# q and k brought into their transposed form by DMA instead of TensorE, in a decoder block on eight cores

### Which function is being tuned?

```python
h = _rmsnorm(x, g_mix_pre)
proj = jnp.einsum('bsd,de->bse', h, w_in) + b_in
u_pool, q, k, v, gates = jnp.split(proj, IN_SPLITS, axis=-1)
y_pool = _multiscale_pool(u_pool, w_pool, pool_scale)
q = _partial_rotary(q.reshape(B, S, 8, 64), cos, sin)      # 16 of 64 columns turn
k = _partial_rotary(k.reshape(B, S, 2, 64), cos, sin)
y_attn = _sliding_window_sink_attention(q, k, v, attn_sinks)   # scores * 64 ** -0.5
g_pool, g_attn = split(sigmoid(gates))
merged = g_pool * (y_pool @ w_branch_pool) + g_attn * (y_attn @ w_branch_attn)
x = x + _rmsnorm(merged @ w_out, g_mix_post)
h2 = _rmsnorm(x, g_mlp_pre)
x = x + _rmsnorm(square(relu(h2 @ w_up)) @ w_down, g_mlp_post)
```

### What does the change do?

For tiles 2 to 7 TensorE no longer transposes q and k and ScalarE no longer copies them out. SyncE stores each block's qkb to HBM (`q_d`, `k_d`) and reads it back with two transposing DMAs, into qT and kT. The factor -0.125 is now put into the q columns of the weights and of the bias, by two VectorE instructions while tile 0 is in the attention stage, once tile 1 is projected. Tiles 0 and 1 keep the transposes of TensorE. The square, root and norm of the look-ahead tile's fourth block move from the end of a turn into the next one, behind the square and the gain of the post-norm of the last block, and SyncE's store and transposing load of it move with them. At the start `bug` and `sink8` are loaded from ScalarE's queue, the bias of q, k, v is loaded ahead of the fourth block of x, `g_mix_pre` and `b_qkv` come from the host as 128 equal rows, and VectorE halves `bug` after the first two blocks of q, k, v instead of before them.

```diff
@@ -75,11 +75,11 @@
     w_up = din("w_up", [32, 128, 1024])
     w_down = din("w_down", [32, 128, 1024])
-    b_qkv = din("b_qkv", [1, 768])
+    b_qkv = din("b_qkv", [128, 768])
     b_ug = din("b_ug", [128, 20])
     pool_scale = din("pool_scale", [128, 4])
     attn_sinks = din("attn_sinks", [1, 8])
-    g_mix_pre = din("g_mix_pre", [1, D])
+    g_mix_pre = din("g_mix_pre", [128, D])
     g_mix_post = din("g_mix_post", [1, D])
@@ -93,6 +93,8 @@
     h2_d = scratch("h2_d", [TOK_PER_CORE, D], BF16)
     x1_d = scratch("x1_d", [TOK_PER_CORE, D], F32)
+    q_d = scratch("q_d", [TOK_PER_CORE, 512], BF16)
+    k_d = scratch("k_d", [TOK_PER_CORE, 128], BF16)
@@ -339,6 +342,18 @@
             sp.dma_start_transpose(out=hT[:, s, :, b * 128:(b + 1) * 128], in_=h_d[rows(n, b), :]).then_inc(
                 *inc("ht%d" % (s * 4 + b), n, b, by=16))
+
+        def store_qk(n, b):
+            sp.wait_ge(*ge("rope", n, b, 3))
+            sp.wait_ge(*ge("qkvp", n, b, 2))
+            sp.dma_start(out=q_d[rows(n, b), :], in_=qkb[:, b % 2, 0:512]).then_inc(*inc("qs%d" % (b % 2), n, b, "q", by=16))
+            sp.dma_start(out=k_d[rows(n, b), :], in_=qkb[:, b % 2, 512:640]).then_inc(*inc("qs%d" % (b % 2), n, b, by=16))
+
+        def qk_back(n, b):
+            sp.wait_ge(*ge("qs%d" % (b % 2), n, b))
+            sp.wait_ge(*ge("s_mm", n - 1, 2 * b + 1, 1))
+            sp.dma_start_transpose(out=qT[:, b, :, :], in_=q_d[rows(n, b), :]).then_inc(*inc("qt%d" % b, n, "q", by=16))
+            sp.dma_start_transpose(out=kT[:, key_columns((n % 4) * 4 + b)], in_=k_d[rows(n, b), :]).then_inc(*inc("qt%d" % b, n, by=16))
@@ -379,12 +394,11 @@
         load_x(0, 0)
-        const(gpre[:], g_mix_pre.partition_broadcast(128), "c_gpre")
-        for b in range(1, 4):
-            load_x(0, b)
-        const(bqkv[:], b_qkv.partition_broadcast(128), "c_qkv")
-        const(bug[:], b_ug, "c_bug")
-        const(sink8[:], attn_sinks.partition_broadcast(128), "c_sink")
+        const(gpre[:], g_mix_pre, "c_gpre")
+        load_x(0, 1)
+        load_x(0, 2)
+        const(bqkv[:], b_qkv, "c_qkv")
+        load_x(0, 3)
         const(pscale[:], pool_scale, "c_small", "pscale")
@@ -398,6 +412,8 @@
         const(gpre2[:], g_mlp_pre.partition_broadcast(128), "c_gains")
         for t in range(-1, NT):
+            if 1 <= t < LAST:
+                store_qk(t + 1, 3)
             if t >= 1:
@@ -407,8 +423,8 @@
                 if t == LAST:
                     store_h2(t - 1, 2)
-                if t + 2 < NT:
-                    norm_out(t + 2, 3)
+                if t < LAST:
+                    qk_back(t + 1, 3)
             if t == 0:
@@ -416,12 +432,13 @@
                     norm_back(2, b)
                 load_res(0, 1)
-            if 0 < t and t + 2 < NT:
-                norm_back(t + 2, 3)
             if t >= 1:
                 store_h2(t - 1, 3)
                 if t < LAST:
                     load_res(t, 1)
+            if 0 < t and t + 2 < NT:
+                norm_out(t + 2, 3)
+                norm_back(t + 2, 3)
             if t == LAST - 1:
@@ -444,6 +461,8 @@
                     load_dn(c)
             for b in range(1, 4):
+                if 0 <= t < LAST - 1:
+                    store_qk(t + 2, b - 1)
                 if 0 <= t < LAST - 1 and b >= 2:
@@ -453,6 +472,8 @@
                 if 0 <= t and t + 3 < NT:
                     norm_out(t + 3, b - 1)
+                if 0 <= t < LAST - 1:
+                    qk_back(t + 2, b - 1)
                 if t == LAST:
@@ -520,6 +541,8 @@
                 take(f + 1, "qkvp", n, b, 2)
                 pe.wait_ge(*(ge("hTc", n, b) if n < 2 else ge("ht%d" % (n % 3 * 4 + b), n, b)))
+                if (n, b) == (2, 0):
+                    pe.wait_ge(*ge("wsc", 0))
             for k in ks:
@@ -573,7 +596,7 @@
             take(5, "ex", a, hs, 3)
             s = ps
-            pe.wait_ge(*ge("qkev", a, tb, 1))
+            pe.wait_ge(*(ge("qkev", a, tb, 1) if a < 2 else ge("qt%d" % tb, a)))
             for g2 in range(2):
@@ -693,7 +716,7 @@
                     if fo < 7:
                         fuse(fo + 1)
-                if 0 < a < NT and fo == 0:
+                if a == 1 and fo == 0:
                     qk_transposes(a, 3)
@@ -712,8 +735,6 @@
                     prob_transposes(a, 7)
                 if n < NT:
-                    if t >= 0 and b > 0:
-                        qk_transposes(n, b - 1)
                     pool_in(n, b)
@@ -847,6 +868,9 @@
             sc.activation(out=tab[:], in_=angt, func=AF.Sin).then_inc(*inc("c_act", name))
+        with nc.allow_non_contiguous_dma(reason="small constant load"):
+            sc.dma_start(out=bug[:], in_=b_ug).then_inc(*inc("c_bug", "", by=16))
+            sc.dma_start(out=sink8[:], in_=attn_sinks.partition_broadcast(128)).then_inc(*inc("c_sink", "", by=16))
         sc.wait_ge(*ge("c_pool", "mhalf"))
@@ -913,6 +938,8 @@
                     gate(t, fo, 0)
                     gate(t, fo, 1)
+                if 0 < t <= NT - 3 and fo == 1:
+                    pre_square(t + 2, 3)
             if t < 0:
@@ -921,13 +948,9 @@
                     post_square(t, b - 1)
                 if n < NT:
-                    if t >= 0 and b > 0:
-                        qk_evict(n, b - 1)
                     if 0 <= t < NT - 3 and b < 3:
                         pre_square(t + 3, b)
                     pool_in(n, b)
-                    if 0 <= t < NT - 3 and b == 3:
-                        pre_square(t + 3, b)
                 if a == 0 and b == 1:
@@ -990,6 +1013,8 @@
             if n == 0 and b == 0:
                 ve.wait_ge(*ge("c_qkv", ""))
+            if (n, b) == (2, 0):
+                ve.wait_ge(*ge("wsc", 1))
             if n >= 2:
@@ -997,7 +1022,7 @@
                 before = divmod(n * 4 + b - 2, 4)
                 ve.wait_ge(*ge("rope", *before, 3))
-                ve.wait_ge(*ge("qk_tr", *before))
+                ve.wait_ge(*(ge("qk_tr", *before) if before[0] < 2 else ge("qs%d" % (b % 2), *before)))
             heads = pair(f)[:, 0:640].rearrange("p (h d) -> p h d", h=10)
@@ -1121,10 +1146,10 @@
                                    op0=ALU.min, op1=ALU.mult))
         after(ve.reciprocal(out=invc[:], in_=invc[:]))
+        qkv(0, 0)
+        qkv(0, 1)
         ve.wait_ge(*ge("c_bug", ""))
         same("c_dve", "consts", as_=after(ve.tensor_scalar(out=bug[:, 4:20], in0=bug[:, 4:20], scalar1=0.5, scalar2=None, op0=ALU.mult)))
-        qkv(0, 0)
-        qkv(0, 1)
         qkv(0, 2)
@@ -1164,7 +1189,7 @@
                     mlp_norm(t - 1, 2)
                     residual(t - 1, 3)
-                if fo == 1 and 0 < t <= NT - 3:
+                if fo == 3 and 0 < t <= NT - 3:
                     norm(t + 2, 3)
@@ -1183,6 +1208,11 @@
                 if t < 0 and b < 2:
                     norm(2, b)
+                if t < 0 and b == 0:
+                    ve.wait_ge(*ge("qkv_mm", 1, 3))
+                    ve.tensor_scalar(out=wqkv[:, :, 0:512], in0=wqkv[:, :, 0:512], scalar1=-0.125, scalar2=None, op0=ALU.mult).then_inc(*inc("wsc", 0))
+                    ve.wait_ge(*ge("qkvp", 1, 3, 2))
+                    ve.tensor_scalar(out=bqkv[:, 0:512], in0=bqkv[:, 0:512], scalar1=-0.125, scalar2=None, op0=ALU.mult).then_inc(*inc("wsc", 1))
                 if 0 <= t < LAST and b > 0:
@@ -1250,7 +1280,8 @@
             po.wait_ge(*ge("rope", n, b, 2))
             if n > 0 or b >= 2:
-                po.wait_ge(*ge("qk_tr", *divmod(n * 4 + b - 2, 4)))
+                before = divmod(n * 4 + b - 2, 4)
+                po.wait_ge(*(ge("qk_tr", *before) if before[0] < 2 else ge("qs%d" % (b % 2), *before)))
             po.tensor_tensor(out=qkb[:, q, :].rearrange("p (h d) -> p h d", h=10)[:, :, 0:16], in0=ra, in1=rb,
@@ -1355,6 +1386,8 @@
                 if t >= 0 and fo > 0:
                     merge(t, fo - 1)
+                if 0 < t <= NT - 3 and fo == 2:
+                    root(PRE, t + 2, 3, "presq", EPS)
                 if t == 0 and fo in SQUARES_2:
@@ -1388,7 +1421,7 @@
                 if n < NT and t >= 0:
                     rope(n, b)
-                if 0 <= t < NT - 3:
+                if 0 <= t < NT - 3 and b < 3:
                     root(PRE, t + 3, b, "presq", EPS)
```

More of the change, by code:

```diff
@@ L31 @@
     "presq", "hTc", "u", "qkev", "gp", "ga", "ex", "yat", "fused", "postsq", "x1sq", "relu", "ffsq", "c_act",
-    "h", "qkvp", "cp", "sk", "nm", "ptm", "rec", "y_last", "t12", "mixn", "x1", "h2", "diff", "act", "ffn", "c_dve",
+    "h", "qkvp", "cp", "sk", "nm", "ptm", "rec", "y_last", "t12", "mixn", "x1", "h2", "diff", "wsc", "act", "ffn", "c_dve",
     "rs", "win", "halo", "pn", "merged", "rope", "y", "c_pool")
@@ L225, in build_once @@
     dma_events += ["xl0", "xl1", "xl2", "xl3", "hst0", "hst1", "rl0", "rl1", "rl2", "rl3", "xs0", "xs1", "xs2", "xs3", "hs0", "hs1", "xb0", "xb1", "xb2", "ys0", "ys1", "ys2"]
+    dma_events += ["qs0", "qs1", "qt0", "qt1", "qt2", "qt3"]
```

(4 more changed lines are left out.)

### What did one profiled run look like?

The page is one execution under the profiler, slowest core; times in us unless marked ns, Lnnn a source line. Parts: engine busy times, 40 slices in busy tenths (PEclk is TensorE's granted clock), DMA queues, the critical chain, the costliest instruction groups (busy, mean ns, idle before and its releaser), DMA issues.

```text
span 1602.4 us, 25213 instructions; the slowest of 8 cores (1595.9 to 1602.4 us)
## 1 busy us (share of the span) xinstructions
PE 1556.0 (97%) x7928; PEld 717.1 (45%) x7928; DVE 697.2 (44%) x1097; ACT 548.1 (34%) x1336; POOL 549.0 (34%) x697
## 2 busy tenths in 40 slices
PE   3899999999999999999999999999999999999998
PEld 2444444444444444444444444444444444444443
DVE  4566858576766657545123032042141240330421
ACT  3665545454545445334123022031131130220320
POOL 3756767677676746310110110200201201102001
PEclk9999999999999999999999999999999999999999
DMA  9765857576766635587130130120120301201101
GB/s 203 144 144 106 218 99 211 106 207 109 191 126 178 112 107 131 149 292 228 42 105 1 53 79 1 71 62 10 70 53 27 100 6 53 79 1 66 40 1 66
DMA packets 103152, 162.22 MB, mean 101 GB/s; under 512 B 64112, under 2 KB 64112, under 8 KB 102128
## 3 DMA queue, kind: packets, MB, share of 16 engines
q1 hardware_dynamic: 100128, 132.81, 28.2%
q0 software_dynamic: 2896, 27.79, 11.1%
HBM read 125.45 MB, written 65.01 MB: 119 GB/s over the span
## 4 chain that ended last, share of the span: by engine, by line
PE 91%; DVE 2%; issue 2%; DMA 2%; POOL 1%; ACT 1%; SPq 0%; DVEq 0%; POOLq 0%; ACTq 0%
PE ps L737 14%; PE pb L620 11%; PE pt L737 7%; PE pa L758 7%; PE pa L757 7%; PE pv L737 7%; PE pb L757 6%; PE pb L758 6%; PE pa L635 6%; PE pa L649 3%; PE pb L525 3%; PE pa L650 3%; PE ps L555 3%; DMA bug<-b_ug 2%; PE pb L526 2%
## 5 line engine op out<-in xcount | busy, mean ns | idle before, releaser
L1235 POOL TENSOR_SCALAR stats<-stats 128x1 f32<-128x1 f32 x127 | 30.0, 236 | 791.5 <-ACT tmp L967 690.2
L1204 DVE TENSOR_TENSOR act<-rl 128x512 bf16<-128x512 f32 x256 | 190.1, 747 | 221.1 <-ACT rl L952 220.0
L737 PE MATMUL ps<-h2T,wup 128*128 128x512 bf16 x1024 | 231.5, 379 | 0.0
L620 PE MATMUL pb<-hT,wmix 128*128 128x512 bf16 x960 | 226.0, 380 | 0.8 <-ACT wmix L827 0.5
L757 PE MATMUL pa<-wdn,act 128*128 128x512 bf16 x512 | 194.0, 379 | 0.0
L758 PE MATMUL pa<-wdn,act 128*128 128x512 bf16 x512 | 194.0, 379 | 0.0
L757 PE MATMUL pb<-wdn,act 128*128 128x512 bf16 x480 | 181.9, 379 | 0.0
L758 PE MATMUL pb<-wdn,act 128*128 128x512 bf16 x480 | 181.9, 379 | 0.0
L737 PEld LDWEIGHTS ps<-h2T,wup 128*128 128x128 bf16 x1024 | 100.2, 98 | 120.8
L620 PEld LDWEIGHTS pb<-hT,wmix 128*128 128x128 bf16 x960 | 87.3, 98 | 101.4 <-issue 12.6
L814 ACT ACTIVATE prob<-ps,att 128x129 f32<-128x129 f32 x256 | 91.0, 369 | 101.5 <-DVE att L1019 97.1
(11 more groups left out here) (196 smaller groups left out, 2309.3 us busy)
## 6 DMA issues: line engine op xcount, KB each, us to landing
xres<-x SPq DMA_DIRECT2D x34, 512.0 KB, 4.7
xb<-x_d SPq DMA_DIRECT2D x32, 512.0 KB, 3.2
y<-xb SPq DMA_DIRECT2D x31, 512.0 KB, 2.6
xin<-x SPq DMA_DIRECT2D x30, 512.0 KB, 5.4
x_d<-xres SPq DMA_DIRECT2D x30, 512.0 KB, 4.7
h_d<-h2b SPq DMA_DIRECT2D x32, 256.0 KB, 2.7
s_wup<-w_up POOLq DMA_DIRECT2D x16, 512.0 KB, 6.1
s_wdn<-w_down POOLq DMA_DIRECT2D x16, 512.0 KB, 5.8
```

Source lines behind the costliest of these rows:

```text
L620: m = pe.matmul(bank[f], lhsT=wmix[:, fo, c0:c0 + 128], rhs=hT[:, t % 3, k, :], start=k == 0, stop=k == 7)
L737: m = pe.matmul(bank[4 + j % 4], lhsT=wup[:, j, k, :], rhs=h2T[:, t % 2, k, :], start=k == 0, stop=k == 7)
L1204: ve.tensor_tensor(out=act[:, j, :], in0=r, in1=r, op=ALU.mult).then_inc(*inc("act", t, j))
```

### What were the times without the change?

| | before |
|---|---|
| device time, median of 3 runs | 1604.87 us (1604.43 to 1606.34) |
| the profiled execution's own time | 1603.79 us |
| its span, slowest core | 1602.4 us (cores 1595.9 to 1602.4) |
| TensorE busy | 1556.0 us, 97% of the span |
| VectorE, ScalarE, GpSimd busy | 697.2, 548.1, 549.0 us |
| granted TensorE clock, mean of each core | 0.996 to 1.0 |
| chain that ended last | PE 91%, DVE 2%, issue 2%, DMA 2% |
| DMA engines' busy share, 0 to 38 us | 0.93, at 198 GB/s |
| DMA engines' busy share, 380 to 940 us | 0.48, at 127 GB/s |

### What was predicted before the run?

The prediction took TensorE to bound the mixer and loads to bound the start: 1604.9 - 5.5 (head) - 6.7 (transposes) + 1.0 (scaling and new waits) = 1593.7 us, range 1588 to 1602.

### What happened to the run time?

New time over old: 0.9954, so close to no change.

| | before | after |
|---|---|---|
| device time, median | 1605.53 us | 1598.0 us |
| the profiled execution's own time | 1603.79 us | 1597.36 us |
| its span, slowest core | 1602.4 us | 1596.1 us |
| mean span of its 8 cores | 1600.0 us | 1593.2 us |

The ratio of after to before is 0.9954, with a 95% interval of 0.9945 to 0.9964: faster by 0.46%, some 7.4 us of 1605.5. The forecast was 11.2 us. In some executions of most kernels the cores of one die ran at a lower granted clock and took longer: the ratios, their intervals and the medians of the two runs on the move are of the others alone, and of the kernel without the move, whose profiled execution was such a one, cores 4 to 7 are read.

A forecast was written before the change was run, and what follows sets the result against it.

The forecast's parts named there:

- TensorE bounds the mixer, so what is taken off it counts in full: Mixer: TensorE is busy 97% of the span; 24 blocks lose their transposes, 0.28 us each, 6.7 us saved.
- The start of the kernel gives 5.5 us: Head: VectorE's `bug` wait goes, saving 5.5 of TensorE's 6.5 us rope wait; the bias load is the next limit.
- The DMAs have room, and the scores want q and k late: Mixer: engines 0.48 busy; store plus transposing load take about 10 us, and scores want the result most of a turn later.
- the rival of the forecast: Mixer: SyncE's order delays residual loads and norm stores, 0.6 us per block, head's gain half lost: 1609.6 us; slower 0.07.
- 1 us for the weights' scaling and new waits: Added cost: 0.5 us for VectorE's stop to scale the weights and 0.5 us for small new waits.

### Why the prediction had the direction and was off in the size

The main cause of the measured 7.5 us (1605.5 to 1598.0 us) is TensorE's work that is gone: 24 blocks no longer have their q and k transposed by it. With the transposing DMAs and the old start of the kernel it took 1598.48 us, all of the gain. A second thing was needed for it, which gives nothing by itself: the look-ahead tile's fourth block had to move out of the post-norm's way. Without that move the same kernel was as slow as before (ratio 1.0013, interval 0.9995 to 1.003).

**TensorE bounds the mixer, so what is taken off it counts in full: right.** Per block the next matmul started 0.28 us after the first of the five transposes, and 24 x 0.28 = 6.7 us was the term. From the first matmul of the output projection to the first of the MLP the mean of the eight cores fell from 548.8 to 542.6 us, by 6.2 us, and by 7.3 us (to 541.5) with the old start. The 6.2 us are a little under what the missing work is worth: from 625 to 645 us the granted clock was 0.91 on six of the eight cores of the changed kernel and on one of the kernel before, and 1.00 on the others. With that drop core 5 of the changed kernel took 542.8 us for the mixer, without it core 4 took 541.1. The 219 ns that the profile lists for each of the five transposes, 1.1 us in all, would have been the wrong price: the distance between the starts of what stands before and behind them is the right one.

**The start of the kernel gives 5.5 us: wrong, it gave about nothing.** This is the step that missed, by 5.2 us (5.5 against 0.3), which is more than the whole difference between 11.2 and 7.5 us. The rest of the forecast's sum, 6.7 - 1.0 = 5.7 us, came out larger: with the old start of the kernel the time fell by 7.0 us. The forecast took away VectorE's 6.4 us wait for `bug` and asked only whether the bias of q, k, v would be there; it took the bias's earlier place for a pure gain. But the DMA engines were busy 0.93 of the first 38 us, so an earlier load is paid for by one behind it. The fourth block of x stood behind the bias now, its norm started at 24.2 to 29.7 us instead of 20.3 to 23.1, and VectorE's own order has that norm and 4 us of constants ahead of the first q, k, v block. The wait had another name (TensorE for the fourth norm 3.3 us, VectorE for its statistics 9.96 us), and the first pooling matmul started at 39.2 instead of 39.5 us, in the mean of the cores. Three runs show it. The new start alone had a ratio of 0.9994 (0.9985 to 1.0004), no difference. With the fourth block of x loaded ahead of the bias and all else as changed, the norm started at 21.0 to 23.8 us and the time was 1592.71 us, 5.3 us less, though the bias then took 17.9 instead of 13.7 us to land: the size that the forecast had put on the head, for a kernel that was not the one at hand. With the two constants read as one row again, and the order kept, it stayed at 1598.25 us, so the larger reads are not the cause. By its records the load of `bug` itself went as hoped: from ScalarE's queue it landed in 4.7 us, from SyncE's, behind the larger loads, in 29.0 us. The Trainium skill, "DMA: Bandwidth & Descriptors", section "Queues, rings and completion order", says that each DMA engine takes turns, packet by packet, between the queue rows that have work for it; the trace agrees, as a small load in a queue of its own did not wait for the megabytes in the other.

**The DMAs have room, and the scores want q and k late: right as to q and k, incomplete as to the rest.** No wait of TensorE for qT or kT shows in the mixer. But the room was read from the wrong stretch: 0.48 busy is the mean of 380 to 940 us, of which the part behind 696 us is the MLP. From 140 to 380 us it was 0.65 and became 0.83, and other DMAs got longer: the stores of h landed in 6.8 instead of 4.8 us. The forecast named this route only as SyncE's order making residual loads and norm stores late. It came another way, over ScalarE: a square writes into the buffer that the store reads. With the fourth look-ahead block in its old place such squares waited for stores up to 5.7 us, and 31.5 us in all on one core, where no core had more than 6.5 us before. The store behind one such wait was issued 0.5 us behind the norm that made its data, and took 9.2 us to land. The last of these squares in a turn held up the post-norm's square behind it, and TensorE waited for the bank that this one reads, three times on that core, 8.0 us in all and up to 4.0 at once; around the two longest of these waits its granted clock fell as well, to 0.73 and 0.76 in the mean of 5 us. The move took that wait off the path. So the rival of the forecast, 1609.6 us, was near to what the kernel is without the move (1607.5 us), by another mechanism. The forecast did not mention the move, and the move decided the outcome: that the time lay between 1588 and 1602 us all the same is in part luck.

**1 us for the weights' scaling and new waits: about right, the scaling too dear.** The instruction that scales the 4096 columns of weights took 1.22 us, at 94.6 us, and no engine waited for it. TensorE's waits from 140 to 600 us rose from 2.1 to 3.0 us on the slowest core, 0.9 us where 0.5 was counted for new waits.

### What carries over to other kernels?

When the DMA engines are full at the start of a kernel, a load that moves forward moves the next one back: follow the whole list of loads, and each engine's own order behind them, before a wait that goes away is counted as time. When work moves from a full engine to DMAs, look less at whether its result comes in time than at what else waits for DMAs there, above all for buffers that a store must have left; take such work out of the order ahead of whatever frees the full engine's banks. And try the parts of a change in both directions: the move alone was worth nothing, and its absence cost all of the gain.

### What did the runs show of the hardware?

Transposing loads cost DMA time out of proportion to their bytes. In the kernel before, between 140 and 380 us on core 3, the DMA records have those of h in packets of 256 bytes, 3.3 MB in 414 us of engine time, and the plain stores with rows of 2048 bytes, 6.3 MB in 268 us: three times the time for a byte. The two rows are the same stretch, before and after: busy time of TensorE, its weight loads, VectorE, ScalarE and GpSimd with instructions, granted clock, DMA share and GB/s.

```profile
140.00:380.00 240.00, 237.91 (x1355) 111.53 (x1352) 167.47 (x280) 124.96 (x360) 168.78 (x217) 1.00 0.65 155
```

```profile
140.00:380.00 240.00, 237.09 (x1310) 109.51 (x1309) 170.56 (x286) 118.69 (x345) 170.46 (x218) 1.00 0.83 170
```

The rate rose by 15 GB/s, a tenth, the busy share by 0.18, more than a quarter. By the same records about half of that, 0.09, is in packets of 256 bytes (the transposing loads of q and k, and the small stores of k, whose rows are as short), 0.02 in the stores of q, and about 0.07 is added by no new transfer: as many packets as before of 2048, 4096 and 32768 bytes, each taking longer. The packets under 512 B rose from 64112 to 84848 in the whole run.

The VectorE instruction with one 16-bit source and a 16-bit result, both in SBUF, was far quicker for each element than those with two sources of 32 bits: the scaling of the weights in place, 128x4096 bf16, took 1217 ns, 0.30 ns an element of a partition. The norm, 128x1024 from SBUF, took 1.28 us, 1.25 ns an element, and the bias's addition out of PSUM 0.65 us for 480, 1.4 ns an element. Whether the width of the source, the number of sources or the operation makes the difference is not shown by these runs. The Trainium skill, "VectorE: DVE Perf Modes", section "What auto-detection actually checks", says that an instruction takes its fastest mode, of four elements a cycle, if every tensor is 16-bit with a step of one element, and its single source and its destination are in SBUF with suitable dimensions. The row agrees in so far as it is more than four times as quick for each element as the other two.
